# A two-block transformer kernel on one Trainium2 core: the rotary exchange of halves moved from TensorE to VectorE

## What was changed

The dimensions of each head of the first block are put in another order: (half, 2 groups, 16) becomes (2 groups, half, 16), so that the two partners of an exchange lie 16 partitions apart in one quadrant of 32. In the second block they already lie in one quadrant (8 or 16 apart). The exchange is now one VectorE `stream_shuffle` inside each quadrant, and the sign goes into the sine table.

- **Rotary step.** `pe_rope` becomes `pe_head_sums` (the sum of squares alone, first block only). DVE shuffles `y` to `z`, and then multiplies `z` in place with the sine table. POOL's cosine product waits for the shuffle instead of the PE product.
- **Weights of the "r" units.** A piece is loaded by four DMAs of 32 columns each (128-byte runs) instead of one of 128 columns (two key units of each layer) or two of 64 (eight query units). The split by ACT and DVE reads it in runs of 16 elements from the two halves of the slot, and writes them in the new order.
- **Small loads.** The gains are loaded by sixteen DMAs instead of eight. The constants lose `rot1` (128 columns), the rotary tables the two other matrices and the DMA for them.

```diff
-        def pe_rope(e, stage, n, T, M, rot, normed):
-            if normed:
-                ps, when = bank.take((stage, "bo", n), c_ln.at(stage, n))
...
-            ps, when = bank.take((stage, "ro", n), d_z.at(stage, n))
+        def pe_head_sums(e, stage, n, T):
+            ps, when = bank.take((stage, "bo", n), c_ln.at(stage, n))
             for w in when:
                 e.wait_ge(*w)
-            e.wait_ge(*c_ev.at(stage, "y", n))
-            e.matmul(ps[0:M, 0:NX], rot[0:M, 0:M], work[n % 2][0:M, 0:NX], start=True, stop=True).then_inc(*p_ro.up(stage, n))
+            e.wait_ge(*c_sq.at(stage, n))
+            for a, b in segs(T):
+                i = e.matmul(ps[:, a:b], K("bones"), work[2 + n % 2][:, a:b], start=True, stop=True)
+            i.then_inc(*p_bo.up(stage, n))
...
         def pool_rope(e, stage, n, M, cos):
-            e.wait_ge(*p_ro.at(stage, n))
+            e.wait_ge(*d_sw.at(stage, n))
...
-            e.wait_ge(*p_ro.at(stage, n))
+            e.wait_ge(*c_ev.at(stage, "y", n))
             if n:
                 e.wait_ge(*d_o.at(stage, n - 1))
-            e.tensor_tensor(z[0:M, 0:NX], bank.of[stage, "ro", n][0:M, 0:NX], sin[0:M], ALU.mult).then_inc(*d_z.up(stage, n))
+            e.stream_shuffle(z[0:M, 0:NX], y[0:M, 0:NX], swap).then_inc(*d_sw.up(stage, n))
+            e.wait_ge(*d_sw.at(stage, n))
+            e.tensor_tensor(z[0:M, 0:NX], z[0:M, 0:NX], sin[0:M], ALU.mult).then_inc(*d_z.up(stage, n))
...
+def head_halves(w, o, apart):
+    return [(lambda b, x=x, g=g: b[:, 512 * x:512 * x + 512].rearrange("p (k g n) -> p k g n", k=KD, g=2)[:, :, g],
+             w[:, o + apart * g + 32 * x:o + apart * g + 32 * x + 32].rearrange("(k p) n -> p k n", p=128))
+            for x in (0, 1) for g in (0, 1)], 1024
+
+def turned_heads(t):
+    return t.rearrange("p (x a i) -> p a x i", x=2, i=16)
...
+SWAP16 = [i ^ 16 for i in range(32)]
+SWAP8 = [i ^ 8 if i < 16 else i for i in range(32)]
...
-                e.activation(m.WH[:, o:o + many], halves.aps[s][:, 0:many], ACT.Copy).then_inc(*hi.up(X.key, q))
+                e.activation(in_heads(X, u, m.WH[:, o:o + many]), heads_of(X, u, halves.aps[s], many), ACT.Copy).then_inc(*hi.up(X.key, q))
...
-                        enumerate(("qg_a", "kg_a", "qg_b", "kg_b")) for a in (128, 192)]
+                        enumerate(("qg_a", "kg_a", "qg_b", "kg_b")) for a in (128, 192) for x in (0, 1)]
...
-                if c:
-                    pe_rope(e, "ra", c - 1, NX, 128, ROT[:, 0:128], False)
-            pe_rope(e, "ra", 11, NX, 128, ROT[:, 0:128], False)
...
-            pe_rope(e, "rp", 0, NX, 96, ROT[:, 128:256], False)
...
-                if h:
-                    pe_rope(e, "ru", h - 1, NX, 96, ROT[:, 128:256], False)
```

More of the change, by code:

```diff
@@ L32, in constants @@
     parts["bones"] = (p[:, None] // 64 == p[None, :] // 64).astype(f)
[L34 to L40, removed]
     def tables(ang, start, half, width, n):
@@ L47, in tables @@
                 c[b + start + i] = np.cos(ang[:, i % half])
-                s[b + start + i] = np.sin(ang[:, i % half])
+                s[b + start + i] = np.sin(ang[:, i % half]) * f(-1.0 if i < half else 1.0)
         return c, s
@@ L191, in __init__ @@
         self.key, self.slots = key, slots
-        self.pieces, self.units, self.n, self.unit, self.plain = [], [], 0, {}, {}
+        self.pieces, self.units, self.n, self.unit, self.plain, self.heads = [], [], 0, {}, {}, set()
     def split(self, name, cols, *pieces):
@@ L200, in split @@
         self.unit[name] = len(self.units)
+        if name[0] == "r":
+            self.heads.add(len(self.units))
         self.units.append((first, self.n, cols, size))
@@ L420, in mixer_weights @@
                                 for q in (0, 1)])
-            jobs = [((("r", a)), column(w_in, 256 * a)) for a in (0, 1)]
-            jobs += [(("r", 2 + 4 * a + c),
-                      piece(*[w_in[:, 512 + 512 * a + 64 * c + 256 * g:576 + 512 * a + 64 * c + 256 * g] for g in (0, 1)]))
-                     for a in (0, 1) for c in range(4)]
+            jobs = [((("r", a)), head_halves(w_in, 256 * a, 64)) for a in (0, 1)]
+            jobs += [(("r", 2 + 4 * a + c), head_halves(w_in, 512 + 512 * a + 64 * c, 256)) for a in (0, 1) for c in range(4)]
             jobs += [(("c", fp, part, f), column(w_in, 1536 + 512 * part + 256 * fp + 128 * f))
@@ L532, in multiplied, with heads_of, in_heads @@
             return dn.at(X.key, u, "half") if q < X.units[u][1] - 1 else dn.at(X.key, u)
+        def heads_of(X, u, t, many):
+            return turned_heads(t[:, 0:many]) if u in X.heads else t[:, 0:many]
+        def in_heads(X, u, t):
+            return t.rearrange("p (a x i) -> p a x i", x=2, i=16) if u in X.heads else t
         def act_high(e, X, u):
@@ L939, in pe_proj @@
                 if n:
-                    pe_rope(e, X.key, n - 1, rope_T(l, n - 1), 128, K("rot1"), True)
-            pe_rope(e, X.key, 9, rope_T(l, 9), 128, K("rot1"), True)
+                    pe_head_sums(e, X.key, n - 1, rope_T(l, n - 1))
+            pe_head_sums(e, X.key, 9, rope_T(l, 9))
             for j, name in enumerate(CONV):
```

48 lines of the change are left out of this document (19 added, 29 removed).

## What the kernel has to compute

```python
def apply_rope(x, cos, sin):                      # first block, heads of 64, half = 32
    half = HEAD_DIM // 2
    x1, x2 = x[..., :half], x[..., half:]
    return jnp.concatenate([x1 * c - x2 * s, x2 * c + x1 * s], axis=-1)

def rotary(x, pos, theta, rot_dim):               # second block
    half = rot_dim // 2                           # 8 (dilated heads of 64, rot_dim 16), 16 (latent heads of 96, rot_dim 32)
    x1, x2 = xr[..., :half], xr[..., half:]
    rot = jnp.concatenate([x1 * cos - x2 * sin, x2 * cos + x1 * sin], axis=-1)
    return jnp.concatenate([rot, x[..., rot_dim:]], axis=-1)
```

## Baseline

| what | us |
|---|---|
| median of three runs | 3600.15 (3597.76 to 3604.09) |
| span of the profiled execution | 3596.7 |
| the median beyond that span | 3.45 |
| PE busy | 3375.6 (94%) |
| DVE / ACT / POOL busy | 1241.8 (35%) / 1023.8 (28%) / 197.5 (5%) |
| mean granted TensorE clock | 0.980 |

### Profiler output for the unedited kernel

The page is one execution under the profiler, slowest core; times in us unless marked ns, Lnnn a source line. Parts: engine busy times, 40 slices in busy tenths (PEclk is TensorE's granted clock), DMA queues, the critical chain, the costliest instruction groups (busy, mean ns, idle before and its releaser), DMA issues.

```text
span 3596.7 us, 48683 instructions
## 1 busy us (share of the span) xinstructions
PE 3375.6 (94%) x21614; PEld 2272.8 (63%) x21618; DVE 1241.8 (35%) x1745; ACT 1023.8 (28%) x1641; POOL 197.5 (5%) x118
## 2 busy tenths in 40 slices
PE   7999999999899999989999998898879999989998
PEld 5787667887544443467768874333227766868887
DVE  3235642223421111144563343111124434353333
ACT  3523541213310000036353232000012344243323
POOL 0100000211100000001000221000001010020000
PEclk9999999999899999999999998999999999999999
DMA  7440014222499889822102327999992121323332
GB/s 227 132 139 24 1 51 123 61 65 88 172 372 400 345 340 398 333 65 81 37 1 77 94 82 290 409 408 409 409 336 76 37 57 30 97 62 94 99 98 67
DMA packets 360129, 601.35 MB, mean 167 GB/s; under 512 B 48786, under 2 KB 242672, under 8 KB 359792
## 3 DMA queue, kind: packets, MB, share of 16 engines
q1 hardware_dynamic: 357024, 596.62, 46.8%
q10 hardware_dynamic: 2896, 1.61, 0.2%
HBM read 596.09 MB, written 2.10 MB: 166 GB/s over the span
## 4 chain that ended last, share of the span: by engine, by line
PE 85%; DMA 7%; DVE 5%; ACT 2%; issue 1%; ACTq 0%; POOL 0%; DVEq 0%; SPq 0%
PE ps L581 32%; PE ps L1925 6%; PE ps L2303 5%; PE ps L1075 4%; PE ps L1920 4%; PE ps L633 3%; PE ps L1164 3%; PE ps L1928 3%; PE ps L1959 3%; PE ps L1125 3%; PE ps L1339 3%; DMA ring<-in_w_e_down 3%; DMA ring<-in_w_e_up 2%; PE ps L602 2%; PE ps L1955 2%; PE ps L1850 2%
## 5 line engine op out<-in xcount | busy, mean ns | idle before, releaser
L581 PE MATMUL ps<-xh,wh 128*128 128x512 f32 x1912 | 647.2, 377 | 20.0 <-DVE xl L2142 9.8
L581 PE MATMUL ps<-xh,wl 128*128 128x512 f32 x1912 | 631.6, 368 | 0.0
L581 PE MATMUL ps<-xl,wh 128*128 128x512 f32 x1912 | 630.1, 368 | 0.0
L554 DVE TENSOR_TENSOR wl<-ring,wh 128x1024 fp32r<-128x1024 f32 (+1 forms) x259 | 333.9, 1289 | 441.0 <-ACT wh L545 439.4
L581 PEld LDWEIGHTS ps<-xh,wh 128*128 128x128 f32 x1912 | 330.4, 189 | 105.9 <-issue 33.3
L545 ACT ACTIVATE wh<-ring 128x1024 fp32r<-128x1024 f32 (+1 forms) x259 | 271.9, 1050 | 424.1 <-PE ps L581 163.2
L581 PEld LDWEIGHTS ps<-xl,wh 128*128 128x128 f32 x1912 | 329.8, 189 | 63.5 <-issue 4.5
L581 PEld LDWEIGHTS ps<-xh,wl 128*128 128x128 f32 x1912 | 329.5, 189 | 61.4
L1925 PE MATMUL ps<-ring,arena 128*32 128x512 f32 x2048 | 267.3, 594 | 1.0 <-DVE arena L1707 1.0
L1920 PE MATMUL ps<-ring,arena 128*64 128x512 f32 x984 | 227.0, 599 | 17.4 <-DMA ring<-in_w_e_up 8.7
L1920 PEld LDWEIGHTS ps<-ring,arena 128*64 128x64 f32 x984 | 66.6, 137 | 155.3 <-issue 102.7
(11 more groups left out here) (278 smaller groups left out, 4329.8 us busy)
## 6 DMA issues: line engine op xcount, KB each, us to landing
ring<-in_w_e_gate SPq DMA_DIRECT2D x128, 1024.0 KB, 9.4
ring<-in_w_e_down SPq DMA_DIRECT2D x128, 1024.0 KB, 8.7
ring<-in_w_e_up SPq DMA_DIRECT2D x123, 1024.0 KB, 9.3
ring<-in_w_in SPq DMA_DIRECT2D x116, 512.0 KB, 3.9
ring<-in_w_ada SPq DMA_DIRECT2D x96, 512.0 KB, 4.7
ring<-in_w_ff SPq DMA_DIRECT2D x64, 512.0 KB, 3.9
ring<-in_w_out SPq DMA_DIRECT2D x24, 512.0 KB, 3.6
ring<-in_w_in SPq DMA_DIRECT2D x40, 256.0 KB, 3.9
```

Of the source, the lines that this page charges most:

```text
L554: e.tensor_tensor(m.WL[:, o:o + many], halves.aps[s][:, 0:many], m.WH[:, o:o + many].bitcast(F32), ALU.subtract).then_inc(*lo.up(X.key, q))
L581: i = e.matmul(ps[0:M, a:b], w[:, k, 0:M], h[:, k, a:b], start=k == 0 and p == 0, stop=k == 7 and p == 2)
```

## A guess before measuring

PE was taken to bound the kernel, with 85% of the chain of waits. Gains of 8.6 + 7.0 + 11.7 + 5.7 - 2.2 = 30.8 us off 3600.15 gave 3569.4 us, range 3561 to 3583.

## Timing with the edit

The edit saved 0.74% of the run time.

| | before | after |
|---|---|---|
| median, us | 3599.36 (3597.76 to 3604.09, 4 runs) | 3573.34 (3571.84 to 3576.51, 4 runs) |
| profiled span, us | 3596.7 | 3571.3 |
| mean granted TensorE clock | 0.980 | 0.979 |

The ratio is 0.9926, with a 95% interval of 0.9914 to 0.9939: 26.0 us less in medians, 25.4 in spans, where 30.8 were forecast.

A forecast was written before the change was run, and what follows sets the result against it.

The forecast's parts named there:

- Layer 0: Ten exchanges of 0.86 us leave PE, which is the chain there: gain 8.6 us.
- Layer 1: Ten exchanges go, but a two-step loop through ACT, DVE's low part and PE's product holds steps at 6.55: gain 7.0 us.
- "ra": Twelve exchanges go: ten units at 5.44 us save 9.1, the way to the value units 2.6; gain 11.7 us.
- R: Length of a rotary step on DVE, shuffle and contention with POOL included: 3.3 us, between 2.1 and 4.0.
- "rp" and "ru": Nine exchanges go and DVE's queue, 20.1 us up to rotary step 5, becomes the bound: gain 5.7 us.
- Runs of 16, and loads: Splits reading 16-element runs and query pieces loaded in 128-byte packets: both taken to cost zero.
- point 7: Load cost: 14.1 ns per 256-byte packet, so a 128-byte-run piece takes 1.8 to 3.6 us, hidden in a 6.55 us step.
- Start: Eight more gain loads on ACT's queue delay PE's first instruction, with landing perhaps shorter: -2.2 us, between -3 and -1.
- dear splits and a dear shuffle: Rival: splits slow by up to 0.9 us, shuffle 1.14 us; layer 1 gains 1, total 3578; 15%.
- an exchange of four instructions' worth: Rival: shuffle goes quadrant by quadrant, 2.8 us, making a DVE rotary step 5.4; total 3585; 6%.
- loads that starve PE: Rival: short load runs stall PE in layers 0 and 1, making the kernel slower, 3620 at 49 ns a packet; 4%.
- a gain lost in the expert stages: Rival, no change: saved time is waited for in the transfer-bound expert stages; 3600; 4%.

The follow-up runs named there:

- lowtwice: Changed kernel with DVE making each low part of the "r" weights twice in layer 1; median 3580.68 us, 7.2 above the changed kernel.
- again: The changed kernel run once more, unaltered; 3573.45 us against 3599.55 for the kernel before.
- twice: Changed kernel with every shuffle done twice on DVE; median 3578.75 us, 4.6 above the changed kernel.
- poolout: Changed kernel with POOL's cosine product in "ra", "rp" and "ru" written to its own buffer, not waiting for the shuffle; median 3569.29 us.
- oldw: Changed kernel with the "r" weights loaded and split in the old order, serving for times only; median 3572.37 us.
- gain4: Changed kernel with four gain loads instead of sixteen, plus two small DVE copies to place them; median 3568.1 us.
- rows8: Changed kernel with the eight gain loads of the kernel before, in old order, serving for times only; 3565.26 us in one run.
- best_again: Second run of the changed kernel with four gain loads and POOL's product in its own buffer; median 3564.13 us.
- best: Changed kernel with both four gain loads and POOL's product in its own buffer; median 3564.55 us.
- actextra: Changed kernel with ACT copying each projected tile twice in layer 1; median 3579.78 us, 5.6 above the changed kernel.
- late7: Changed kernel with seven more useless small loads on ACT's queue ahead of the last gain load; median 3578.95 us.

## Afterwards

### Why the prediction was right, and where its sum was off

The measured 3573.3 lies in the range of 3561 to 3583, and the sign is right. The forecast of 30.8 us promised 4.8 too much in medians and 5.4 in spans. By its points:

- **Layer 0** (8.6): 8.7. The steps lost the exchange: 11.82 became 10.96 and 10.81 in turn.
- **Layer 1** (7.0): 6.1. The loop was right: 6.59 a step for 6.55, and lowtwice moved it by half of what was added. Six steps gained by it, 3.8 us, where five and 3.35 were forecast. The last pair was right too: from ACT's last "y" copy to its copy of the second convolution unit 14.44 us went to 13.31, 1.1 less. The term that was mis-sized is "the first three steps gain 0.86", 2.6 us. The first interval, 8.43 us, has no exchange in it and stayed; the next two went from 7.64 to 7.13 and 6.89. They gained 1.3. The first of these was held by a wait that the prediction left out: ACT's third copy, at 1619.31, waits for DVE's scaling of the first tile, whose buffer it takes.
- **"ra"** (11.7): 11.8, with units of 5.44. The products gained 8.3 us (9.1 in again) and the value units 2.8, where 9.1 and 2.6 were forecast; that the stage agrees to 0.1 us is in part luck, since it was 10.7 in again. twice shows the 1 us to spare behind product 11 as well: two more shuffles, 1.5 us, lengthened the value units by 0.7.
- **R** (3.3): about 3.35. The shuffle is 0.735 us for the 0.69 taken, and POOL's product went from 1.29 to 1.79, as the row beside the low part had said. The Trainium skill, "GPSIMD Engine Reference", section Key points, has GpSimd contend with VectorE instructions of two SBUF inputs. The traces agree: beside the sine product, which has two, POOL took 1.79, and beside the shuffle, which has one, it kept its 1.30 (poolout).
- **"rp" and "ru"** (5.7): 5.6. The waits I named are there, 2.3 for the low part and 0.5 for the copy, and poolout and twice move them as a bound by the chain of DVE and POOL must. The queue of point 5 came out piece by piece, 20.0 us for 20.1.
- **Runs of 16, and loads** (nothing): oldw shows it, in the layers' times. But the price of a packet in point 7 was misread. In the window of 67 GB/s the packets are the 512-byte ones of the convolution pieces, since loads run six pieces ahead; taken as 256-byte ones they seemed to cost 14.1 ns, half of 28.8. So "half the bytes cost half" compared 512-byte packets with themselves. The price is some 18 ns at 256 bytes and 13.5 at 128, and a piece takes 3.5 us of the engines, the upper end of 1.8 to 3.6. It cost nothing because a step has 6.6 us. The Trainium skill, "DMA: Bandwidth & Descriptors", Specifications, wants 512 bytes or more for the line rate. The traces agree that short packets move less: 128 bytes in 13.5 ns, 512 in 28.8. No run shows whether a read-modify-write is behind it.
- **Start** (-2.2): -4.8. This step failed. I took the landing as shortening because the large loads drain; they kept all DMA engines busy until 24 us, and it lengthened from 5.87 to 8.25 us. gain4 and rows8 take the whole loss of the start back in their traces.
- Not in the sum: +2.0 us in the merge and the experts of layer 0. again has +0.4 there (514.6 and 780.1), so this is mostly the single execution.

Start 2.6, layer 1 0.9 and these 2.0 make up the difference of 5.4 to the spans' 25.4, within 0.1. Of the rivals, dear splits and a dear shuffle are refuted by 1.04, 1.23 and 0.735 us, an exchange of four instructions' worth by the same 0.735, loads that starve PE by the 3.5 us a piece, and a gain lost in the expert stages by their 780.0 and 780.5 us in layer 0.

### What to carry to other kernels

An exchange in a product of its own was worth what it held on PE (0.86 to 0.91 us each) where PE was the chain, and what the next bound left of it elsewhere. Price what moves to DVE as a whole chain, with POOL in it, and ask at once whether POOL must wait for the new instruction: a buffer of its own gave 2.6 us. Count the small loads that stand before the first instruction: twelve fewer gave 5.9 us of start in the trace and 4.2 in medians, nearly as much as all of "ru". And see which packets a window really holds before a price is worked out from it.

### What the runs showed of the hardware

- A shuffle in quadrants of a 128x512 fp32 tile took 0.735 us, 0.04 more than a sum over it, and 0.014 for its mask.
- POOL's 128x512 product took 1.29 us alone and beside a shuffle, 1.79 beside a DVE product for 0.69 us of it. In poolout it was DVE that paid as well: the sine product rose from 0.69 to 0.96 on average in "rp" and "ru", and the low parts in "ra" from 1.23 to 1.43.
- In loads from HBM a packet of 128 bytes took 13.5 ns, one of 256 some 18 and one of 512 28.8 (oldw and the earlier trace rows), so the same bytes took 0.35 of the DMA engines in 128-byte runs and 0.24 in 256-byte ones.
- The last gain load landed in 5.6 to 5.9 us when ACT issued it by 9.1 us, and in 8.25 and 9.24 when issued at 11.55 and 13.60.
- The granted clock fell in places that changed from execution to execution of one kernel (0.79 at 600 to 608 us in best_again, 1.00 in best). At 2910 to 2920 us again, oldw, twice, actextra and late7 had 0.83 to 0.85 and after, gain4 and rows8 1.00; from the first product of "ru" to the last key product again, oldw, actextra and late7 took 41.9 us, the three at 1.00 took 41.1.
